# Expert matrices of the first two groups loaded in the order in which buffers come free; routing scratch and indexer weights moved

## What was changed

For groups 0 and 1 a new function `early` names the place of each of the 20 single matrices (w3 and w2 of group 0, all of group 1), and `early_matrix` loads it. There are two more places than before: "apart" is now slabs 4 and 5 in one piece, and "beside" is made of slab 8, half of slab 3 and one row buffer. SyncE issues each matrix behind the count that frees its place. The quarters of group 0's w1 stay, and count in other semaphores. From group 2 on the loop is as before. The routing scratch moves from slab 5 to slab 2, since slab 5 now holds a matrix. The indexer's weights, issued by GpSimd after step 3 before, are now issued by SyncE behind the last expert quarters, and their rounded copy on ScalarE moves from behind group 0 to behind the last step. A dozen semaphores are merged into fewer, with offsets.

```diff
-        apart = slab[:, 4:9:4, :]
+        apart = slab[:, 4:6, :].rearrange("p a b -> p (a b)")
+        beside = (slab[:, 8, 0:D], slab[:, 8, D:2 * D], slab[:, 3, D:2 * D], rows[:, 0, :])
...
-        logit = slab[:, 5, 0:TT * 72].rearrange("p (t n) -> p t n", t=TT)
+        logit = slab[:, 2, 0:TT * 72].rearrange("p (t n) -> p t n", t=TT)
...
+        def early(group, i, j):
+
+            at = {(0, 1): (4, 5, "s0", "s1"), (0, 2): ("apart", "beside", 0, 1),
+                  (1, 0): (2, 3, 4, 5), (1, 1): ("s0", "s1", 0, 1), (1, 2): (4, 5, "apart", "beside")}[group, i][j]
+            if at == "beside":
+                return beside
+            whole = apart if at == "apart" else spare[int(at[1])] if isinstance(at, str) else ring[:, at, :]
+            n = 512 if i < 2 else D
+            return [whole[:, n * c:n * c + n] for c in range(UNIT // n)]
...
+            def early_matrix(group, i, j):
+
+                blocks, landed_ = early(group, i, j), S(f"early_landed{group}{i}")
+                src = a[("w1", "w3", "w2")[i]][PACK * group + j].rearrange("(p c) n -> p c n", p=P)
+                if blocks is beside:
+                    sp.dma_start(slab[:, 8, :], src[:, 0:2, :].rearrange("p c n -> p (c n)")).then_inc(landed_, 16)
+                    sp.dma_start(beside[2], src[:, 2, :]).then_inc(landed_, 16)
+                    sp.dma_start(beside[3], src[:, 3, :]).then_inc(landed_, 16)
+                else:
+                    whole = bass.AP(blocks[0].tensor, blocks[0].offset, [blocks[0].ap[0], [1, UNIT]])
+                    sp.dma_start(whole, src.rearrange("p c n -> p (c n)")).then_inc(landed_, 16)
...
             wait_used(sp, "yg3")
-            expert_matrix(0, 1, 2, 1)
+            early_matrix(0, 1, 2)
             wait_used(sp, "yc1")
-            expert_quarter(0, 0, 0, 0)
+            first_quarter(0)
             wait_used(sp, "yc3")
-            expert_quarter(0, 0, 1, 0)
+            first_quarter(1)
             wait_read(sp, "yc0", "yc1", "yc2", "yc3")
-            expert_matrix(0, 1, 3, 1)
+            early_matrix(0, 1, 3)
+            early_matrix(0, 2, 0)
             wait_used(sp, "mix0_1")
-            expert_quarter(0, 0, 2, 0)
+            first_quarter(2)
+            early_matrix(0, 1, 1)
             wait_used(sp, "mix1_1")
-            expert_quarter(0, 0, 3, 0)
-            expert_matrix(0, 1, 0, 1)
-            expert_matrix(0, 1, 1, 1)
-            expert_matrix(0, 2, 0, 2, apart)
-            for j in range(1, PACK):
-                if j < PACK - 1:
-                    sp.wait_ge(S("quarter_used"), j + 1)
-                else:
-                    sp.wait_ge(S("step_done"), 1)
-                expert_matrix(0, 2, j, 2)
-            stream_group(1, 1, 1)
+            first_quarter(3)
+            early_matrix(0, 1, 0)
+            sp.wait_ge(S("x1_ready"), 2 * TT)
+            early_matrix(0, 2, 1)
+            sp.wait_ge(S("quarter_used"), 1)
+            early_matrix(0, 2, 2)
+            sp.wait_ge(S("quarter_used"), 2)
+            early_matrix(0, 2, 3)
+            sp.wait_ge(S("quarter_used"), 3)
+            early_matrix(1, 0, 0)
+            sp.wait_ge(S("step_done"), 1)
+            early_matrix(1, 0, 1)
+            sp.wait_ge(S("step_done"), 2)
+            early_matrix(1, 0, 2)
+            early_matrix(1, 0, 3)
+            early_matrix(1, 1, 0)
+            early_matrix(1, 1, 1)
+            sp.wait_ge(S("step_done"), 3)
+            early_matrix(1, 1, 2)
+            early_matrix(1, 1, 3)
+            early_matrix(1, 2, 2)
+            early_matrix(1, 2, 3)
+            sp.wait_ge(S("step_done"), 4)
+            early_matrix(1, 2, 0)
+            early_matrix(1, 2, 1)
...
                 expert_quarter(GROUPS - 1, 2, quarter, 1 + 2)
+            sp.dma_start(kiwi, a["w_kiwi"]).then_inc(S("kiwi_landed"), 16)
...
-            pool.wait_ge(S("step_done"), STEPS)
-            pool.dma_start(kiwi, a["w_kiwi"]).then_inc(S("small2_landed"), 16)
+            pool.wait_ge(S("step_done"), 2 * STEPS)
             pool.dma_start(rel_rows, a["rel_bias"]).then_inc(S("small2_landed"), 16)
...
             def split_kiwi():
-                act.wait_ge(S("small2_landed"), 48)
+                act.wait_ge(S("kiwi_landed"), 16)
                 A(r32(kiwi_high), kiwi, ACT.Copy).then_inc(S("high_ready"), 1)
...
             take_y(0)
-            split_kiwi()
             with act.Fori(1, GROUPS - 1) as it:
...
             act.wait_ge(S("step_done"), ALL_STEPS)
+            split_kiwi()
             weights_high(1, "lx1")
```

More of the change, by code:

```diff
@@ L56 @@
 FFN_W = 3
+ROW_PARTS = {"xt": 1, "gla": 2, "conv": 3, "lru": 4, "att": 5}
 PLE = 256
@@ L218, in build @@
         meta_f = slab[:, 3, 512:528].rearrange("p (a j) -> p a j", a=4)
-        logit = slab[:, 5, 0:TT * 72].rearrange("p (t n) -> p t n", t=TT)
[L220 to L226, removed]
+        logit = slab[:, 2, 0:TT * 72].rearrange("p (t n) -> p t n", t=TT)
+        mask = slab[:, 2, 256:256 + TT * NE].rearrange("p (t n) -> p t n", t=TT)
+        mask_a = slab[:, 2, 384:384 + TT * NE].rearrange("p (t n) -> p t n", t=TT)
+        mask_b = slab[:, 2, 512:512 + TT * NE].rearrange("p (t n) -> p t n", t=TT)
+        picked = slab[:, 2, 640:640 + TT * 64].rearrange("p (t i g) -> p t i g", t=TT, i=EPG)
+        e_log = slab[:, 2, 768:768 + TT * 8].rearrange("p (t n) -> p t n", t=TT)
+        onehot = slab[:, 2, 784:784 + TT * 8].rearrange("p (t n) -> p t n", t=TT)
+        e_exp = slab[:, 2, 800:800 + TT * 8].rearrange("p (t n) -> p t n", t=TT)
         kT = slab[:, 7, 0:512].rearrange("p (h t) -> p h t", h=NKV)
@@ L257, in build @@
         rel_table = slab[0:NH, 5, 0:511]
-        slotted = slab[:, 5, 896:1024]
+        slotted = slab[:, 2, 896:1024]
         def indexer_head(j, m):
@@ L310, in slot, with wait_early @@
             return ring[:, j, :] if step % 2 == 0 else (ring[:, 4, :], ring[:, 5, :], spare[0], spare[1])[j]
+        def early(group, i, j):
[6 more added lines that the diff above has]
+            return [whole[:, n * c:n * c + n] for c in range(UNIT // n)]
+        def wait_early(eng, group, i):
+            eng.wait_ge(S(f"early_landed{group}{i}"), 16 * PACK + (32 if i == 2 else 0))
         def wait_expert(eng, step, j, use):
-            if step % 2 == 0 and j == 0:
-                eng.wait_ge(S("expert_landed00"), 16 * use)
-            else:
-                eng.wait_ge(S(f"expert_landed{step % 2}{j}"), 16 * (use + 1))
+            eng.wait_ge(S(f"expert_landed{step % 2}{j}"), 16 * (use - STEPS + 1))
         def wait_used(eng, name):
@@ L329, in wait_landed @@
             n = UNITS[part].index(name)
-            eng.wait_ge(S(f"unit_landed{n % STREAM}"), 16 * (part * (len(UNITS1) // STREAM) + n // STREAM + 1))
+            eng.wait_ge(S(f"unit_landed{n % STREAM}"), 16 * (part * (len(UNITS1) // STREAM + 1) + n // STREAM + 1))
         def split_count(part, name):
@@ L404, in _, with expert_matrix, first_quarter @@
                     sp.dma_start(cols[:], a["cols"]).then_inc(S("cols_landed"), 16)
-            def expert_matrix(group, i, j, step, place=None):
+            def expert_matrix(group, i, j, step):
                 name, at = ("w1", "w3", "w2")[i], bass.ds(PACK * group + j, 1)
                 src = a[name][at] if not isinstance(group, int) else a[name][PACK * group + j:PACK * group + j + 1]
-                if place is None:
-                    dst, src = slot(step, j), src.rearrange("e (p c) n -> p (e c n)", p=P)
-                else:
-                    dst, src = place, src.rearrange("e (p a c) n -> p (e a) (c n)", p=P, a=2)
-                sp.dma_start(dst, src).then_inc(S(f"expert_landed{step % 2}{j}" if place is None else "apart_landed"), 16)
+                sp.dma_start(slot(step, j), src.rearrange("e (p c) n -> p (e c n)", p=P)
+                             ).then_inc(S(f"expert_landed{step % 2}{j}"), 16)
+            def early_matrix(group, i, j):
[5 more added lines that the diff above has]
+                    sp.dma_start(beside[3], src[:, 3, :]).then_inc(landed_, 16)
+                else:
+                    whole = bass.AP(blocks[0].tensor, blocks[0].offset, [blocks[0].ap[0], [1, UNIT]])
+                    sp.dma_start(whole, src.rearrange("p c n -> p (c n)")).then_inc(landed_, 16)
+            def first_quarter(quarter):
+                src = a["w1"][0:PACK].rearrange("e (p c) n -> p e c n", p=P)[:, :, 2 * quarter:2 * quarter + 2, :]
+                sp.dma_start(ring[:, quarter, :].rearrange("p (e c n) -> p e c n", e=PACK, c=2), src
+                             ).then_inc(S(f"unit_landed{quarter}"), 16)
             def expert_quarter(group, i, quarter, step):
@@ L670, in tile_by_tile, with as_counted @@
                         full(last, f"{pre}{u}_{t}")
-            def as_counted(name):
-                return {2 * j: lambda j=j: pe.wait_ge(S(name), j + 1) for j in range(4)}
+            def as_counted(name, before_=0):
```

(99 more changed lines are left out.)

1 line of the change is left out of this document (removed).

## The computation

```python
def expert_block(args):
    xb, e = args
    hdn = jax.nn.silu(xb @ w1[e]) * (xb @ w3[e])
    return hdn @ w2[e]
...
x = layer_norm(DEEPNORM_ALPHA * x + mix, ln1_g[l], ln1_b[l])
ffn = hier_moe(x, w_router_group[l], b_router_group[l], w_router_expert[l],
               b_router_expert[l], w1[l], w3[l], w2[l])
x = layer_norm(DEEPNORM_ALPHA * x + ffn, ln2_g[l], ln2_b[l])
...
xn = _rmsnorm(x, mix_norm[l])        # second block
h = xn @ w_in[l]                     # holds the indexer's ki and wi ("kiwi" in the kernel)
```

## Where the time went without the edit

| | |
|---|---|
| time, median of 3 runs | 1731.22 us (1728.52 to 1734.39) |
| span of the profiled execution | 1731.4 us |
| PE busy | 1368.5 us (79%) |
| POOL busy | 609.4 us (35%) |
| ACT, DVE busy | 446.1 us, 444.8 us (26% each) |
| HBM read | 537.41 MB, mean 311 GB/s over the span |
| chain that ended last | PE 67%, DMA 28% |

### One profiled run, no edit

How to read it: one execution, slowest core, us unless ns; L and a number is a source line. 1 busy time by engine, 2 the same in 40 slices (tenths; PEclk the granted TensorE clock), 3 DMA queues, 4 the chain that set the end, 5 groups by cost and what they waited for, 6 DMA issues and landing times.

```text
span 1731.4 us, 21023 instructions
## 1 busy us (share of the span) xinstructions
PE 1368.5 (79%) x8812; PEld 966.2 (56%) x8812; DVE 444.8 (26%) x973; ACT 446.1 (26%) x602; POOL 609.4 (35%) x485
## 2 busy tenths in 40 slices
PE   7999998777556756674766477557799999899998
PEld 7899996433123313331332133222699989788886
DVE  3995554100000000000000000000415643355303
ACT  4454741000000000000000000000547554555534
POOL 6886790000000000000000000000487968698894
PEclk9999998888778878876887788688799999999999
DMA  9453467999999999999999999999455444455551
GB/s 365 149 185 113 178 257 302 383 423 428 426 428 429 429 427 429 429 429 428 429 429 429 428 429 429 429 428 419 161 187 194 172 171 147 146 192 182 184 192 53
DMA packets 46058, 539.52 MB, mean 312 GB/s; under 512 B 4441, under 2 KB 8545, under 8 KB 14625
## 3 DMA queue, kind: packets, MB, share of 16 engines
q1 hardware_dynamic: 42704, 532.44, 75.4%
q0 software_dynamic: 1184, 3.94, 0.6%
q10 hardware_dynamic: 2096, 2.11, 0.4%
HBM read 537.41 MB, written 1.06 MB: 311 GB/s over the span
## 4 chain that ended last, share of the span: by engine, by line
PE 67%; DMA 28%; DVE 1%; SPq 1%; issue 1%; ACT 1%; POOL 1%; DVEq 0%; ACTq 0%
PE bank L601 30%; PE bank L849 14%; DMA ring<-in_w 14%; DMA slab<-in_w 14%; PE bank L834 7%; PE bank L646 5%; PE bank L913 3%; PE bank L651 3%; SPq L414 1%; POOL ring_parts L539 1%; PE bank L902 1%; PE bank L868 1%; DMA ring<-in_units 0%; PE bank L1069 0%; PE bank L1023 0%
## 5 line engine op out<-in xcount | busy, mean ns | idle before, releaser
L539 POOL TENSOR_TENSOR ring_parts<-ring,ring_parts 128x512 fp32r<-128x512 f32 x448 | 594.8, 1369 | 999.1 <-ACT ring_parts L1141 999.0
L849 PE MATMUL bank<-ring,slab 128*32 128x512 f32 x1472 | 255.8, 679 | 164.5 <-DMA ring<-in_w 82.4
L601 PE MATMUL bank<-slab_parts,ring_parts 128*128 128x256 f32 x2560 | 357.6, 284 | 0.0
L601 PEld LDWEIGHTS bank<-slab_parts,ring_parts 128*128 128x128 f32 x2560 | 336.3, 192 | 2.1 <-DVE slab L2139 1.0
L849 PEld LDWEIGHTS bank<-ring,slab 128*32 128x32 f32 x1472 | 68.8, 123 | 337.9 <-issue 336.4
L902 PE MATMUL bank<-ring,slab 128*32 128x512 f32 x752 | 138.0, 719 | 139.8 <-DMA ring<-in_w 70.2
L1141 ACT ACTIVATE ring_parts<-ring 128x2048 fp32r<-128x2048 f32 x114 | 211.9, 1910 | 94.2 <-PE bank L601 92.7
L601 PE MATMUL bank<-ring_parts,slab_parts 128*128 128x512 f32 (+1 forms) x672 | 160.4, 388 | 3.9 <-POOL ring_parts L539 2.8
L902 PEld LDWEIGHTS bank<-ring,slab 128*32 128x32 f32 x752 | 36.9, 129 | 224.7 <-issue 224.0
L1918 DVE TENSOR_TENSOR slab<-slab,bank 128x512 f32<-128x512 f32 x16 | 11.0, 688 | 565.8 <-PE bank L849 565.8
L601 PEld LDWEIGHTS bank<-ring_parts,slab_parts 128*128 128x128 f32 x672 | 125.7, 190 | 31.6 <-POOL ring_parts L539 3.6
(11 more groups left out here) (311 smaller groups left out, 1248.1 us busy)
## 6 DMA issues: line engine op xcount, KB each, us to landing
ring<-in_w SPq DMA_DIRECT2D x143, 2048.0 KB, 19.8
ring<-in_units SPq DMA_DIRECT2D x59, 2048.0 KB, 8.3
slab<-in_w SPq DMA_DIRECT2D x49, 2048.0 KB, 25.8
ring<-in_units SPq DMA_DIRECT2D x2, 1024.0 KB, 9.0
slab<-bias_scratch ACTq DMA_DIRECT2D x2, 1024.0 KB, 8.4
slab<-in_xT SPq DMA_DIRECT2D x1, 1024.0 KB, 5.0
rows<-in_ln_g POOLq DMA_DIRECT2D x2, 512.0 KB, 18.1
slab<-in_x SPq DMA_DIRECT2D x1, 1024.0 KB, 5.0
```

The source lines that it names most:

```text
L539: ins = g.tensor_tensor(r32(w_q), w_q, r32(high_q), ALU.subtract)
L601: return mm(out_, l, r, start=start and first, stop=stop and last)
L849: last = mm(b[CAP * j:CAP * j + CAP, :], xg[:, c, CAP * j:CAP * j + CAP], wt[j][:, c, :], start=c == 0, stop=c == DC - 1, tile_position=(0 ...
```

## On the chip

The kernel now needs 0.56% less time.

The changed kernel takes 1721.82 us (median of 4 runs, 1721.47 to 1723.52), the kernel before 1729.89 us beside it (median of 4, 1728.52 to 1734.39). The ratio is 0.9944, 95% interval 0.9924 to 0.9964: faster by 0.56%, or 9.7 us of 1729.9 (6.2 to 13.1). The profiled execution has a span of 1721.8 us, 9.6 us under that of before. Both kernels run the same 8812 matmuls; PE busy is 1363.8 us (1368.5 before) and POOL busy 608.5 us (609.4). In the slices of the expert stage PE is busy 49% to 76% in the kernel before, a little less than the 55% to 80% named above. Both traced executions are longer than the median of their kernel: a timed run of the changed kernel is 1.7 us longer than its span, so the trace after stands for 1723.5 us and, by the same 1.7 us, the trace before for about 1733.1 us (an estimate).

A forecast was written before the change was run, and what follows sets the result against it. The prediction took the experts as bound by the DMA at 429 GB/s; 4.9 us from the first hole, 4.9 us from the holes behind 300 us and zero for the indexer's weights gave 1731.2 - 9.8 = 1721.4 us, predicted as 1721.5 us, range 1717 to 1727.

The forecast's parts named there:

- the bytes set the end of the stage: Expert stage: bytes unchanged, a 2.10 MB matrix costs 4.9 us at 429 GB/s; only filled idle DMA time moves the end.
- the first hole: Just ahead of the expert stage, 264 to 268 us, nothing moves; one early w2 sent after "yc" fills it, 4.9 us.
- the holes behind 300 us: Stage's first steps, 300 to 304 us (113 GB/s) and 308 to 312 us (127 GB/s): both shrink, 4.9 us gained.
- the delay that stays: Behind 300 us: about 1 us of the 5.8 us in the holes stays as the delay of the first issue.
- each of the two parts brings its half: Ahead of and in the first steps: 4.9 us from the first hole plus 4.9 us from the later holes, 9.8 us.
- what keeps the lead: Through the end of group 0, two more buffers keep SyncE's issues pending, so the two-matrix lead lasts to the last group: 9.8 us.
- the indexer's weights come out even: Second block's start: the kiwi load (544 KB, 1.3 us) leaves the stream but stands ahead of lx1: plus and minus 1.3 us, zero.
- The feared slower case: Second block's start: kiwi load takes 10.9 us, copy and remainder some 4 us more, outweighing the gain: 1736.5 us; slower 0.03.
- when the first quarter is used: Group 0's start: first quarter of w1 used at about 300.3 us, the middle of a 3.64 us row, freeing a buffer at once.

## Afterwards

### Why the prediction was right

**The main cause.** The expert stage is bound by the DMA, and the change moved transfers into stretches in which the DMA stood idle, ahead of the stage and in its first group. From 256 to 340 us the kernel before leaves 17.4 us of DMA time unused (counted as the shortfall from 429 GB/s), the changed kernel 8.5 us. These 8.9 us come back as a lead of 9.0 us when the second block's first product starts, and the kernel is 9.7 us faster (ratio 0.9944, 0.9924 to 0.9964, or 6.2 to 13.1 us; predicted 9.8 us). In five more kernels, each with a part of the change taken back, that lead was within 1.2 us of the idle time saved (1.3 to 11.7 us). That prediction and time agree within 0.1 us is partly luck: one of its terms was too large, as said below, and the interval is wide.

The Trainium skill, page "DMA: Bandwidth & Descriptors", section "Where 436 GB/s comes from", gives 435 GB/s as the ceiling of the ports into SBUF and about 358 GB/s as the limit of HBM for one core, of which it says the latter binds for loads. The 429 GB/s that this stage holds agree with the former; the measurement decides against the latter for one core that runs alone.

**That the bytes set the end of the stage: right.** The prediction said that a 2.10 MB matrix costs 4.9 us and only idle time of the DMA is to be won. With both early w2 matrices of group 0 sent late, idle time fell from 17.4 to 12.2 us and the second block's first product came 5.2 us earlier, the same amount; that kernel was 0.18% faster than the one before (0.07% to 0.29%). That TensorE doesn't read an early matrix until some 329 us made its issue no less valuable: with the second of them issued some 15 us later the gain fell from 0.56% to 0.25% (0.13% to 0.38%), and with the first some 23 us later to 0.31% (0.19% to 0.43%).

**That the first early w2 fills the first hole, 4.9 us: right in size.** From 256 to 272 us idle time went from 8.4 to 3.5 us.

**That the holes behind 300 us give 4.9 us more: too much.** From 296 to 340 us idle time went from 7.0 to 3.6 us, 3.4 us. The term that was mis-sized is the delay that stays: 1 us was set for it, and at 300 to 304 us alone 2.2 us stayed (194 GB/s). SyncE issues at 300.89 us behind the first quarter, when the queue is already nearly dry (135 GB/s from 300 to 301 us), and the rate is up again only from 303 us (98 GB/s the microsecond before, 377 GB/s then). The sum itself gives 4.8 us from its own terms (5.8 less 1), not 4.9. From 272 to 296 us the idle time is 0.6 us less, but among the seven traced kernels it goes from 1.1 to 2.4 us there, so no gain can be read from it.

**That each of the two parts brings its half: not so, they need each other.** The prediction added 4.9 us for the first hole and 4.9 us for the rest, and named the two more buffers and group 1 only as what keeps the lead. (Of these two places only one, "beside", is new; "apart" took a w2 of group 0 in the kernel before as well, and now serves group 1 a second time.) With group 1 put back into the order of before, and both early matrices still ahead, the kernel took as long as the one before (ratio 1.0001, 0.9989 to 1.0012): the two matrices were through sooner, the queue then ran dry from 312 to 320 us (16 and 33 GB/s), and idle time was 16.1 us. The order alone gave 0.18% (0.07% to 0.29%), the early issues alone nothing that can be told from zero, both together 0.56%.

**That the indexer's weights come out even: right.** The load of 544 KB costs 1.3 us at 429 GB/s wherever it stands. Sent behind the last expert quarter, it makes unit lx1 land 6.23 us behind that quarter's use and not 4.94 us. Taken back into the stream, it gives the 4.93 us again, and the kernel's time stays the same (1721.96 and 1721.82 us). The feared slower case, the load's 10.9 us and the copy and remainder on the path, did not come (its own terms give 1736.3 us, not 1736.5). The time from issue to landing is no cost by itself: it is 20.6 us for this load in the changed kernel, behind the last matrices in the queue, and 1.3 us of it are on the path. As for the rest, the copy (1.11 us from 1203.38 us) ends before lx1 lands, and GpSimd's remainder (2.48 us) is done at 1207.05 us, before it could start on lx1 (1208.31 us). From the landing of lx1 to the second block's first product the kernels need nearly the same: 17.5 us before, 17.7 us after.

**What the prediction took as fixed and is not: when the first quarter is used.** It was put at 300.3 us, from one trace in which its products start at 298.45 us. In the seven traced executions (the two kernels and five variants of the changed one) they start anywhere from 293.85 to 298.53 us, though TensorE's instructions ahead of them are the same. The granted clock makes most of that: the eight matmuls that preload the accumulators take 6.08 us in the kernel before, most of them at the clock share 0.50 (the 1.2 GHz level), and 3.65 us where it is 1.00 (2.4 GHz). An early start means an earlier free buffer: in one execution with an early start, that of the changed kernel with the indexer's weights back in the stream, the hole at 300 us was gone (427 GB/s) and the span was 1719.4 us. So the changed order was worth 9.6 us in one traced execution and 12.0 us in this one, against the one traced before; the runs of one kernel lie 2 to 8 us apart. It fits that the three traced executions with an early start (293.85 to 294.19 us) took 0.9 us less to 0.2 us more than their kernels' medians, and the four with a later one (297.20 to 298.53 us) 0.1 to some 3.3 us more. That this clock explains the spread of the times was not tested.

### What to carry to other kernels

In a stage bound by transfers, sum up the time in which the queue is empty, ahead of the stage too: that is all that an earlier issue or another buffer can win, whatever the consumer waits for. Then follow the queue in order, matrix by matrix, and ask of every moment which buffer is free; sending something earlier wins nothing if the queue only runs dry later (both early matrices without group 1's new order: a ratio of 1.0001). A load moved behind the stream, ahead of the next stage's first unit, comes out even where the whole queue is on the path.

### What the runs showed of the hardware that was not expected

The granted clock fell at different moments in kernels whose TensorE instructions there are the same. A window of the kernel before (busy us, PEclk, DMA share, GB/s), and its preload of the accumulators:

```profile
284.00:288.00 4.00, 4.00 (x10) 2.45 (x10) 2.41 (x16) 0.68 (x4) 0.00 (x0) 0.50 0.99 396
...
285.03 6.08 PE L814 MATMUL bank<-slab,alphas 128*128 128x512 f32 x8
```

The same of the changed kernel with the indexer's weights back in the stream, in the execution whose first quarter came early:

```profile
284.00:288.00 4.00, 3.18 (x15) 1.74 (x13) 3.62 (x22) 0.20 (x1) 0.00 (x0) 1.00 1.02 360
292.00:296.00 4.00, 3.23 (x17) 1.39 (x20) 0.00 (x0) 1.88 (x2) 0.00 (x0) 0.50 0.97 414
...
282.21 3.65 PE L857 MATMUL bank<-slab,alphas 128*128 128x512 f32 x8
```

In one the low level (1.2 GHz) falls into the router's products and the preload of the accumulators and delays the first quarter by 4.6 us (298.45 and 293.85 us); in the other it comes at 292 to 296 us, behind them, and the products on the first quarters take 5.95 us there and not 3.64 us. The first buffer comes free at 297.56 us there all the same, and at 300.89 us in the traced execution of the changed kernel. TensorE had been busy 2.8 to 4.0 us of each 4 us from 272 to 292 us in both, with dense products first and transposes and small products on the router's weights then.

At the start of the second block VectorE has its statistics for the first normalization ready at 1206.5 us in the changed kernel. The step that needs their square root from ScalarE begins at 1211.67 us, after a wait of 3.70 us, since the square root stands behind the copy of lx1 (3.71 us) and a table load (1.28 us). In the kernel before, no such wait shows: the combination ahead of it ran mostly at the low clock (5.68 us and not 3.67 us), so the statistics were ready only at 1219.7 us, and the square root came at 1220.56 us. The Trainium skill, page "ScalarE: Activation LUTs", section "What ACT_TABLE_LOAD costs", gives about 1283 ns for the load itself; the trace agrees with 1.28 us. Whether another order on ScalarE would win any of these 3.7 us was not tried.
